# DSA scores by quarters: the mask inside the contraction for half of them, paired 64-row matmuls for the rest, and a mask written in two halves

## Chip, cores and metric

The kernel runs on all eight cores of one Trainium2 chip. Each core takes half of the query tiles of one of four sequences; the cores don't exchange data. The time is that of the slowest core, in microseconds on the device. One more execution, taken by the profiler, gives the rows shown below.

## What is computed

One decoder layer with two groups of attention heads that run side by side on the same normalised input: a native sparse attention group (compressed, selected and windowed keys) and a DSA group. Of the DSA group an indexer scores all keys, the 256 best keys of each query are kept, and the attention runs over those:

```python
score = where(key_pos <= t, sum_h relu(qi_h . ki) * wi_h, NEG)
_, idx = lax.top_k(score, topk)                  # topk = 256
s = einsum('btgrd,btgkd->btgrk', q_b, k[idx]) * ATTN_SCALE
p = masked_softmax(s, idx <= t)
o = einsum('btgrk,btgkd->btgrd', p, v[idx])
```

The two DSA key groups `g` have four query heads `r` each, of 64 dimensions `d`.

## The kernel before, in words

Each core first projects the keys of its whole sequence (some 250 us): `KT[128, 5, 4096]` holds transposed keys, slot 3 those of the DSA heads, group 0 on partitions 0 to 63 and group 1 on 64 to 127. Slots 0 and 1 hold selected keys in one half and, loaded from `eb`, a block indicator in the other. Then it goes through 16 query tiles, called blocks here, of 128 queries each. Block i sees 2i + 2 key tiles of 128 keys.

**The order of steps** is written out by hand (`STEPS`, `TURNS`). A block has 2i + 2 `dsa` steps, 2i + 2 `sel` steps, and then the one or two `cmp` and up to five `win` steps of the next block. A step is `qk` (scores of one key tile into one of two PSUM buffers `PP`), an exponential on ScalarE into `ET`, and `pv` (eight 65-column matmuls). TensorE issues the scores two turns ahead of `pv`. Into the DSA steps are put index products of the next block (`index_products`, two 64-row matmuls; ScalarE takes their relu into `RR`), and between steps stand pieces of other work (`FILL`): transposes, query and gate projections, and the output projection `out` of two blocks ago, which VectorE adds in `residual`.

**The DSA mask.** The kernel gathers no keys. It computes all scores and adds -30000 for keys below a threshold. VectorE makes the threshold per query: for block j it sums the relus into `SC` (`index_scores`), brackets the 256th largest value (`bracket`) and halves the bracket eleven times over all n = 256(j + 1) columns (`search_pass`). Then `mask_keys` writes `negd[queries, keys]`, 0 or -30000, in one instruction. In `qk` a DSA step takes four matmuls: for each group a 64-row one of keys against queries (`QdT`, 512 columns: four heads of 128 queries), and then a 128-row one of `negd` against four copies of the identity (`i4`), which adds the mask to the 512 columns.

**VectorE's loop** for block i: `residual(i-2)`, `global_factors(i-1)`, `select(i)` (the blocks that the selected branch keeps; TensorE waits for it at the piece `nsT`), `local_factors(i)`, and then `index_scores`, `bracket`, the search and `mask_keys` for block i + 1. The mask of block i + 1 is needed at its first DSA score. Block 15 has no search.

ScalarE, besides exponentials and relus, copies transposed tiles out of PSUM (`read_out_job`; `qT` with w = 1 is the one that writes `QdT`) and evicts the accumulators. GpSimd normalises and mixes. SP issues every DMA, in program order. All matmuls go through the helper at line 649.

Of the kernel before, what the change touches and what calls it, by code (L numbers as in the profile page):

```python
# [8 lines left out]
BF16 = mybir.dt.bfloat16  # L9
# [212 lines left out]
def build():  # L222
# [29 lines left out]
    with ExitStack() as es:  # L252
# [38 lines left out]
        with ExitStack() as es1:  # L291
# [11 lines left out]
            kst2 = [sbuf(es1, "kst2a%d" % k, [128, 8]) for k in range(2)]  # L303
            sbuf(es1, "apart", [128, 1344])
            rawT = sbuf(es1, "rawT", [128, 2, S_LEN], BF16)
# [24 lines left out]
        QnT = [sbuf(es, "QnT%d" % k, [128, 4, 128], BF16) for k in range(2)]  # L330
        QdT = [sbuf(es, "QdT%d" % k, [128, 4, 128], BF16) for k in range(2)]
        xh = sbuf(es, "xhb", [128, 2048], BF16)
# [19 lines left out]
        with ExitStack() as es2:  # L352
# [3 lines left out]
            RR += [junk8[:, k * 2048:(k + 1) * 2048].bitcast(BF16).rearrange("p (a b) -> p a b", b=512) for k in range(2)]  # L356
            negd = sbuf(es2, "negd", [128, S_LEN], BF16)
            xr = sbuf(es2, "xr", [128, 1024])
# [20 lines left out]

        QT = [QnT, QdT]  # L380
        WIDTH = {"cmp": 128, "sel": 65, "win": 65, "dsa": 65}
# [4 lines left out]
        d_e4 = sem("d_e4")  # L386
        d_csc = sem("d_csc")
        d_c1 = sem("d_c1")
        d_stgA = sem("d_stgA")
# [136 lines left out]
        def _(e):  # L526
# [94 lines left out]
            for n in range(N_LOOP + 6, N_ALL):  # L621
                stage_in(n)
            load_cs2(1)
            compressed_done(e)
            load_masks(0)
            e.dma_start(out=KT[0:64, 0, :], in_=eb_d[:, :]).then_inc(d_e4, 16)
            e.dma_start(out=KT[64:128, 1, :], in_=eb_d[:, :]).then_inc(d_e4, 16)
            load_residual(0)
            load_x2(2)
# [17 lines left out]
        def _(e):  # L647
# [185 lines left out]
            def qk(s):  # L833
# [11 lines left out]
                elif kind == "win":  # L845
                    keys, Q = KT[:, 2, ks], QnT[i % 2]
                    if kt == 0:
                        masks = [[(mab[:, 0:128], i4[:])] for _ in range(2)]
                    if kt in (2 * i - 3, 2 * i + 1):
                        masks = [m + [(winneg[:, kt == 2 * i + 1, :], i4[:])] for m in masks]  # L850
                elif kind == "dsa":
                    e.wait_ge(v_negd, i + 1)
                    e.wait_ge(a_F, READ["qT", i, 1])
                    keys, Q = KT[:, 3, ks], QdT[i % 2]
                    masks = [[(negd[:, ks], i4[:])]] * 2
                else:
                    e.wait_ge(d_e4, 32)
                    e.wait_ge(a_F, READ["nsT", i, 0])
                    for g in range(2):
                        if kt == 0:  # L860
                            masks[g].append((mab[:, 0:128], i4[:]))
                        if kt == 2 * i + 1:
                            masks[g].append((mab[:, 128:256], i4[:]))
                if t >= 2:
                    e.wait_ge(a_exp, t - 1)
                for g in range(2):
                    rows = slice(64 * g, 64 * g + 64)
# [65 lines left out]
        def _(e):  # L933
# [105 lines left out]
            def read_out_job(key):  # L1039
# [34 lines left out]
                elif kind == "qT":  # L1074
                    if j >= 2:
                        e.wait_ge(p_sc, TURN[END["dsa" if w else "win", j - 2] - 1] + 1)
                    act(QT[w][j % 2][:], T[:, 0:4, :], AF.Copy).then_inc(a_F, 1)
                elif kind == "mxT":
# [66 lines left out]
        def _(e):  # L1145
# [205 lines left out]
            def mask_keys(j):  # L1351
# [4 lines left out]
                e.wait_ge(p_sc, TURN[END["dsa", j - 1] - 1] + 1)  # L1356
                ts(negd[:, 0:n], SC[:, 0:n], thr[:, 3:4], NEGM, ALU.is_lt, ALU.mult).then_inc(v_negd, 1)

# [73 lines left out]
            compressed_done(e)  # L1432
            e.tensor_copy(out=negd[:, 0:256], in_=mab[:]).then_inc(v_negd, 1)
            for i in range(NQ):
# [297 lines left out]
```

## Time and profile before

| | |
|---|---|
| median of 3 runs | 1536.46 us (1536.45 to 1538.04) |
| the profiled execution | 1535.74 us |
| its span on the slowest core (7) | 1534.2 us |
| TensorE, matmuls | 1142.5 us busy, 74% |
| VectorE | 1140.4 us busy, 74% |
| ScalarE | 1117.6 us busy, 73% |
| GpSimd | 728.1 us busy, 47% |

The span runs from the first to the last instruction of a core. Busy time is the union of an engine's instructions; matmuls are pipelined, so the time of one includes latency that overlaps the next, and a busy TensorE need not be at its peak. "PEld" is TensorE's weight loads. In a timeline, what stands in brackets is how long the engine had been idle and whose instruction ended that.

### The profile page before, as it was taken

To read this page: it belongs to the slowest core of one execution; us is meant where nothing else is said; L and a number is where in the kernel's file an instruction comes from. 1 tells how busy PE (TensorE), PEld (TensorE's weight loads), DVE (VectorE), ACT (ScalarE), POOL (GpSimd) and SP (SyncE) were. 2 spreads that over 40 slices of the span, in tenths; PEclk is the share of its full clock that TensorE was granted. 3 is DMA by queue.
4 is the path that set the end of the run, shared out by engine and by line. 5 is a ranking of instruction groups with operands and counts; after the bars stand their busy time and mean duration, and the time that the engine had idled before them with its cause. 6 is when DMAs were issued, how large, how long until landed. Compare 5 with 4: busy or idle time off the path is not lost.

```text
span 1534.2 us, 35414 instructions; the slowest of 8 cores (1527.8 to 1534.2 us)
## 1 busy us (share of the span) xinstructions
PE 1142.5 (74%) x10724; PEld 605.9 (39%) x10724; DVE 1140.4 (74%) x1895; ACT 1117.6 (73%) x1434; POOL 728.1 (47%) x854
## 2 busy tenths in 40 slices
PE   2776666757677778787877787787878878878695
PEld 1454444423233333343434343443434434335353
DVE  2676665267587788888888899998979889789500
ACT  3777773457576777687787878787887887789685
POOL 2568754778776674654637163532505326020201
PEclk9899998878899899999999999999999999999898
DMA  7566654220011101101010101010000000000001
GB/s 222 163 167 179 184 151 127 72 62 6 15 47 47 47 1 34 47 2 47 2 47 2 47 2 47 1 46 2 17 31 2 31 18 2 32 1 2 29 2 42
DMA packets 37620, 77.54 MB, mean 51 GB/s; under 512 B 6848, under 2 KB 16064, under 8 KB 37056
## 3 DMA queue, kind: packets, MB, share of 16 engines
q1 hardware_dynamic: 37440, 75.27, 16.6%
q8 instruction: 97, 1.59, 0.4%
q14 instruction: 83, 0.68, 0.1%
HBM read 66.87 MB, written 8.39 MB: 49 GB/s over the span
## 4 chain that ended last, share of the span: by engine, by line
PE 36%; ACT 20%; DVE 15%; issue 13%; POOL 7%; DMA 6%; ACTq 1%; SPq 1%; DVEq 0%; POOLq 0%
PE p_pp L649 20%; ACT s_ET L935 11%; PE p_ff L649 9%; DVE s_junk L1344 6%; PE p_oo L649 5%; DMA s_wst<-wQ 3%; ACT s_junk L935 2%; ACT s_RR L935 2%; POOL s_ktmpb L1510 2%; DMA s_wst<-w 1%; POOL s_ktmp2a L1489 1%; DMA s_xta<-x_all 1%; POOL s_wQb L1482 1%; DVE s_kbufa L1149 1%; PE p_ff L652 1%
## 5 line engine op out<-in xcount | busy, mean ns | idle before, releaser
L935 ACT ACTIVATE s_ET<-p_pp 128x1024 bf16<-128x1024 f32 x644 | 641.3, 1027 | 118.5 <-PE p_pp L649 110.8
L1344 DVE TENSOR_SCALAR_CACHE_REDUCE s_junk<-s_SC,s_thr 128x512 uint8<-128x512 f32 (+14 forms) x165 | 429.7, 2604 | 18.0 <-DVE s_thr L1154 0.2
L649 PEld LDWEIGHTS p_oo<-s_Vaug,s_ET 128*128 128x128 bf16 x4960 | 230.9, 99 | 171.7 <-issue 64.1
L649 PE MATMUL p_oo<-s_Vaug,s_ET 128*128 128x65 bf16 x4960 | 261.1, 196 | 14.5 <-ACT s_OcmpA L935 6.0
L1510 POOL TENSOR_TENSOR s_OselA<-s_OselA,s_cfB 128x512 f32<-128x512 f32 x16 | 16.7, 1042 | 431.0 <-DVE s_SC L1149 294.3
L649 PE MATMUL p_pp<-s_QMT,s_KT 128*128 128x512 bf16 x544 | 166.7, 388 | 70.0 <-ACT s_ET L935 62.0
L649 PE MATMUL p_pp<-s_i,s_negd 128*128 128x512 bf16 x544 | 173.1, 401 | 0.0
L649 PE MATMUL p_ff<-s_wQb,s_xhb 128*128 128x512 bf16 (+1 forms) x640 | 150.5, 369 | 18.4 <-ACT s_xhb L935 12.9
L649 PE MATMUL p_pp<-s_QdT,s_KT 64*128 64x512 bf16 x544 | 112.1, 403 | 57.9 <-ACT s_ET L935 33.3
L1154 DVE TENSOR_SCALAR s_thr<-s_thr,s_widths 128x1 f32<-128x1 f32 x330 | 80.3, 243 | 36.6 <-DVE s_thr L1154 0.9
L1149 DVE TENSOR_TENSOR s_xr<-p_ff,s_xr 128x512 f32<-128x512 f32 x32 | 21.7, 687 | 107.7 <-PE p_ff L649 107.6
L649 PE MATMUL p_pp<-s_KT,s_QiT 64*128 64x512 bf16 (+1 forms) x284 | 55.5, 379 | 53.3 <-ACT s_ET L935 50.9
L1157 DVE SCALAR_TENSOR_TENSOR s_SC<-s_RR,s_wi,s_SC 128x512 f32<-128x512 bf16 (+1 forms) x108 | 80.7, 747 | 11.3
L1157 DVE SCALAR_TENSOR_TENSOR s_SC<-s_junk,s_wi,s_SC 128x512 f32<-128x512 bf16 (+1 forms) x105 | 76.5, 728 | 11.0
L1510 POOL TENSOR_TENSOR s_ktmpb<-s_ktmpb 128x256 f32<-128x256 f32 (+2 forms) x192 | 70.2, 366 | 27.5
L649 PEld LDWEIGHTS p_pp<-s_QMT,s_KT 128*128 128x128 bf16 x544 | 41.3, 98 | 105.9 <-issue 87.9
L649 PE MATMUL p_pp<-s_wKb,s_hTa 128*128 128x448 bf16 (+1 forms) x384 | 82.6, 370 | 0.0
L649 PEld LDWEIGHTS p_ff<-s_wQb,s_xhb 128*128 128x128 bf16 x640 | 55.9, 100 | 62.1 <-issue 24.2
L649 PE MATMUL p_ff<-s_wOb,s_mixT 128*128 128x512 bf16 x256 | 74.2, 423 | 1.4 <-ACT s_mixT L935 1.4
L649 PEld LDWEIGHTS p_pp<-s_QdT,s_KT 64*128 64x128 bf16 x544 | 30.7, 93 | 112.7 <-issue 105.7
L1488 POOL TENSOR_TENSOR s_ktmp2a<-s_kbufa,s_csa 128x256 f32<-128x256 f32 x32 | 37.8, 1181 | 74.0 <-DVE s_kbufa L1149 74.0
L935 ACT ACTIVATE s_RR<-p_pp 128x1024 bf16<-128x1024 f32 (+1 forms) x72 | 66.7, 977 | 0.6 <-issue 0.3
(184 smaller groups left out, 2113.6 us busy)
## 6 DMA issues: line engine op xcount, KB each, us to landing
s_xta<-x_all SPq DMA_DIRECT2D x32, 512.0 KB, 5.4
s_wst<-wQ SPq DMA_DIRECT2D x32, 291.5 KB, 4.6
s_wst<-w SPq DMA_DIRECT2D x32, 256.0 KB, 4.7
s_xt<-x_own SPq DMA_DIRECT2D x16, 512.0 KB, 3.6
s_xr<-x_own SPq DMA_DIRECT2D x16, 512.0 KB, 3.7
y<-s_xr SPq DMA_DIRECT2D x16, 512.0 KB, 2.7
s_wst<-wO SPq DMA_DIRECT2D x16, 256.0 KB, 3.9
s_csa<-cs_all SPq DMA_DIRECT2D x32, 64.0 KB, 2.6
```

The costliest lines, as they stand in the source:

```text
L649: return e.matmul(out, lhsT=lhsT, rhs=rhs, start=start, stop=stop, skip_group_check=True)
L652: return e.transpose(out=out, in_=in_, identity=ident)
L935: return e.activation(out=out, in_=in_, func=func, **kw)
L1149: return e.tensor_tensor(out=out, in0=in0, in1=in1, op=op)
L1154: return e.tensor_scalar(out=out, in0=in0, scalar1=s1, scalar2=s2, op0=op0, op1=op1)
L1157: return e.scalar_tensor_tensor(out=out, in0=in0, scalar=scalar, in1=in1, op0=op0, op1=op1)
L1344: e.tensor_scalar(out=junk8[:, 0:n], in0=SC[:, 0:n], scalar1=thr[:, 0:1], scalar2=None, op0=ALU.is_ge, op1=ALU.add, accum_out=thr[:, 1:2]) ...
L1482: e.tensor_scalar(out=dst, in0=wst[n % 3][:, 0:w], scalar1=ngain[:, row:row + 1], scalar2=None, op0=ALU.mult).then_inc(g_cast, 1)
L1488: e.tensor_tensor(out=ktmp2[:, 0:n, 0:32], in0=kb[:, 0:n, 32:64], in1=sA, op=ALU.mult)
L1489: return e.tensor_tensor(out=ktmp2[:, 0:n, 32:64], in0=kb[:, 0:n, 0:32], in1=sB, op=ALU.mult)
L1510: return e.tensor_tensor(out=out, in0=in0, in1=in1, op=op)
```

## The change

The mask and the keys share the partitions. A new tile `KB` takes the place of `negd`. Its upper half holds the keys of group 1, which SP copies there once; its lower half holds the mask of queries 0 to 63. The upper half of `KT`'s slot 3 then holds the mask of queries 64 to 127. `QdT` gets two parts: part 0 has group 0's queries below and the identity above, part 1 the identity below and group 1's queries above. So one 128-row matmul gives group 0's scores with the mask for queries 64 to 127, and another group 1's for queries 0 to 63, 256 columns each. The other two quarters take two 64-row matmuls each, keys and then mask, on the lower and the upper half in turn. A DSA step has six matmuls of 256 columns in place of four of 512. VectorE writes the mask in two instructions of 64 partitions, ScalarE writes `QdT` in two.

```diff
-            negd = sbuf(es2, "negd", [128, S_LEN], BF16)
+            KB = sbuf(es2, "KB", [128, S_LEN], BF16)
...
-        QdT = [sbuf(es, "QdT%d" % k, [128, 4, 128], BF16) for k in range(2)]
+        QdT = [sbuf(es, "QdT%d" % k, [128, 2, 4, 128], BF16) for k in range(2)]
...  SP, after load_cs2(1)
+            e.wait_ge(v_KT, NT)
+            e.wait_ge(p_hid, 2)
+            for c0, c1 in ((0, 512), (512, S_LEN)):
+                e.dma_start(out=KB[64:128, c0:c1], in_=KT[64:128, 3, c0:c1]).then_inc(d_KB, 16)
             compressed_done(e)
             load_masks(0)
             e.dma_start(out=KT[0:64, 0, :], in_=eb_d[:, :]).then_inc(d_e4, 16)
             e.dma_start(out=KT[64:128, 1, :], in_=eb_d[:, :]).then_inc(d_e4, 16)
+            for k in range(2):
+                e.dma_start(out=QdT[k][64:128, 0, :, :], in_=i4_d[64:128, :].rearrange("p (r q) -> p r q", q=128)).then_inc(d_eye, 16)
+                e.dma_start(out=QdT[k][0:64, 1, :, :], in_=i4_d[0:64, :].rearrange("p (r q) -> p r q", q=128)).then_inc(d_eye, 16)
...  TensorE, qk
                     e.wait_ge(v_negd, i + 1)
                     e.wait_ge(a_F, READ["qT", i, 1])
-                    keys, Q = KT[:, 3, ks], QdT[i % 2]
-                    masks = [[(negd[:, ks], i4[:])]] * 2
+                    e.wait_ge(d_eye, 64)
...
+                if kind == "dsa":
+                    Q = QdT[i % 2]
+                    part = [P[:, g, :].rearrange("p (r q) -> p r q", q=128) for g in range(2)]
+                    lo, hi = slice(0, 64), slice(64, 128)
+                    mm(part[0][:, :, hi], KT[:, 3, ks], Q[:, 0, :, hi], True, True)
+                    mm(part[1][:, :, lo], KB[:, ks], Q[:, 1, :, lo], True, True)
+                    mm(part[0][:, :, lo], KT[lo, 3, ks], Q[lo, 0, :, lo], False, False)
+                    mm(part[1][:, :, hi], KB[hi, ks], Q[hi, 1, :, hi], False, False)
+                    mm(part[0][:, :, lo], KB[lo, ks], Q[lo, 1, :, lo], False, True)
+                    m = mm(part[1][:, :, hi], KT[hi, 3, ks], Q[hi, 0, :, hi], False, True)
+                    m.then_inc(p_sc, 1)
+                    return
...  ScalarE, qT
-                    act(QT[w][j % 2][:], T[:, 0:4, :], AF.Copy).then_inc(a_F, 1)
+                    if w == 0:
+                        act(QnT[j % 2][:], T[:, 0:4, :], AF.Copy).then_inc(a_F, 1)
+                    else:
+                        act(QdT[j % 2][0:64, 0, :, :], T[0:64, 0:4, :], AF.Copy)
+                        act(QdT[j % 2][64:128, 1, :, :], T[64:128, 0:4, :], AF.Copy).then_inc(a_F, 1)
...  VectorE, mask_keys
-                ts(negd[:, 0:n], SC[:, 0:n], thr[:, 3:4], NEGM, ALU.is_lt, ALU.mult).then_inc(v_negd, 1)
+                if j == 1:
+                    e.wait_ge(d_KB, 32)
+                ts(KB[0:64, 0:n], SC[0:64, 0:n], thr[0:64, 3:4], NEGM, ALU.is_lt, ALU.mult)
+                ts(KT[64:128, 3, 0:n], SC[64:128, 0:n], thr[64:128, 3:4], NEGM, ALU.is_lt, ALU.mult).then_inc(v_negd, 1)
...  VectorE, ahead of the loop
-            e.tensor_copy(out=negd[:, 0:256], in_=mab[:]).then_inc(v_negd, 1)
+            e.wait_ge(d_KB, 32)
+            e.tensor_copy(out=KB[0:64, 0:256], in_=mab[0:64, :])
+            e.tensor_copy(out=KT[64:128, 3, 0:256], in_=mab[64:128, :]).then_inc(v_negd, 1)
```

A tile of the first phase is also made larger, which moves what lies behind it in memory, and two semaphores are added.

## Rows read from the trace of the kernel before

**Rows 1.** Cores: span and mean granted clock of the fastest and slowest.

```profile
core 4: 1527.8 us, clock 0.950
...
core 7: 1534.2 us, clock 0.943
```

**Rows 2.** The page, busy time of each engine (core 7, here and below).

```profile
PE 1142.5 (74%) x10724; PEld 605.9 (39%) x10724; DVE 1140.4 (74%) x1895; ACT 1117.6 (73%) x1434; POOL 728.1 (47%) x854
```

**Rows 3.** Busy time by stretch, blocks 12 and 14: PE, PEld, DVE, ACT, POOL, clock, DMA.

```profile
1125.40:1224.60 99.20, 78.61 (x773) 40.44 (x772) 87.88 (x113) 81.73 (x93) 35.44 (x45) 0.98 0.06 19
...
1331.00:1435.00 104.00, 81.48 (x818) 41.66 (x816) 93.22 (x110) 87.03 (x92) 8.65 (x8) 0.96 0.04 13
```

**Rows 4.** Waits of VectorE, 640 to 1440 us: total, times, longest.

```profile
DVE s_xr L1149 <- PE p_ff L649: 16.5, 7, 5.0
DVE s_SC L1153 <- ACT s_junk L935: 3.4, 4, 1.8
```

**Rows 5.** Timeline of VectorE, boundary of blocks 12 and 13: start, length, instruction.

```profile
1217.56 2.09 DVE L1154 TENSOR_SCALAR s_negd<-s_SC,s_thr 128x3584 bf16<-128x3584 f32 x1 [0.18 <-DVE s_thr L1149]
1219.57 0.68 DVE L1149 TENSOR_TENSOR s_xr<-p_ff,s_xr 128x512 f32<-128x512 f32 x1
1223.27 0.69 DVE L1149 TENSOR_TENSOR s_xr<-p_ff,s_xr 128x512 f32<-128x512 f32 x1 [3.02 <-PE p_ff L649]
```

**Rows 6.** Timeline of TensorE: first DSA scores of blocks 0, 7, 15; selection.

```profile
315.36 0.39 PE L649 MATMUL p_pp<-s_QdT,s_KT 64*128 64x512 bf16 x2
...
710.18 0.39 PE L649 MATMUL p_pp<-s_QdT,s_KT 64*128 64x512 bf16 x2 [0.75 <-DVE s_negd L1154]
...
1434.98 0.61 PE L649 MATMUL p_pp<-s_QdT,s_KT 64*128 64x512 bf16 x2 [5.74 <-DVE s_negd L1154]
...
1443.82 0.61 PE L652 MATMUL p_ff<-s_i,s_QM 128*128 128x128 bf16 x8 [1.89 <-DVE s_QM L1154]
```

**Rows 7.** Timeline of TensorE, a plain DSA step of block 15.

```profile
1456.07 0.39 PE L649 MATMUL p_pp<-s_QdT,s_KT 64*128 64x512 bf16 x2
1456.40 0.61 PE L649 MATMUL p_pp<-s_i,s_negd 128*128 128x512 bf16 x2
1456.84 0.41 PE L649 MATMUL p_oo<-s_Vaug,s_ET 128*128 128x65 bf16 x8
1457.18 0.39 PE L649 MATMUL p_pp<-s_QdT,s_KT 64*128 64x512 bf16 x2
```

**Rows 8.** Timeline of ScalarE, block 15: ten DSA steps, then eight selected steps.

```profile
1452.65 11.13 ACT L935 ACTIVATE s_ET<-p_pp 128x1024 bf16<-128x1024 f32 x10 [0.31 <-PE p_pp L649]
...
1484.00 7.76 ACT L935 ACTIVATE s_ET<-p_pp 128x1024 bf16<-128x1024 f32 x8
```

**Rows 9.** Timeline of TensorE, end of the compression MLP at 2.4 GHz.

```profile
296.64 2.25 PE L649 MATMUL p_pp<-s_rawT,s_wKb 64*128 64x255 bf16 x38
```

**Rows 10.** Groups of VectorE, the masks: smallest, largest, all; those after 570 us.

```profile
L1154 DVE TENSOR_SCALAR s_negd<-s_SC,s_thr 128x512 bf16<-128x512 f32 x1 | 0.5, 489 | 0.2 <-DVE s_thr L1149 0.2
...
L1154 DVE TENSOR_SCALAR s_negd<-s_SC,s_thr 128x4096 bf16<-128x4096 f32 x1 | 2.4, 2353 | 0.2 <-DVE s_thr L1149 0.2
...
L1154 DVE TENSOR_SCALAR s_negd<-s_SC,s_thr 128x512 bf16<-128x512 f32 (+14 forms) x15 | 23.6, 1571 | 2.6 <-DVE s_thr L1149 2.5 <-PE p_pp L649 0.2
...
L1154 DVE TENSOR_SCALAR s_negd<-s_SC,s_thr 128x1536 bf16<-128x1536 f32 (+10 forms) x11 | 20.0, 1821 | 1.9 <-DVE s_thr L1149 1.8 <-PE p_pp L649 0.2
```

**Rows 11.** Waits of VectorE, 360 to 500 us.

```profile
DVE s_xr L1149 <- PE p_ff L649: 12.4, 3, 7.0
```

**Rows 12.** Timeline of SP: loads ahead of block 0.

```profile
302.74 0.33 SPq L594 DMA_DIRECT2D s_cmpneg<-cmpneg  x1
...
303.58 0.91 SPq L626 DMA_DIRECT2D s_KT<-eb  x1
```

**Rows 13.** Groups of ScalarE: the copy of the DSA queries.

```profile
L935 ACT ACTIVATE s_QdT<-p_ff 128x512 bf16<-128x512 bf16 x16 | 9.9, 616 | 2.1 <-PE p_ff L652 2.1
```

**Rows 14.** Busy time of the last DSA stretch, columns as in rows 3.

```profile
1443.82:1480.50 36.68, 34.26 (x361) 18.20 (x362) 0.86 (x2) 30.24 (x31) 3.22 (x3) 1.00 0.01 2
```

More of the change, by code:

```diff
@@ L303, in build @@
             kst2 = [sbuf(es1, "kst2a%d" % k, [128, 8]) for k in range(2)]
-            sbuf(es1, "apart", [128, 1344])
+            sbuf(es1, "apart", [128, 1632])
             rawT = sbuf(es1, "rawT", [128, 2, S_LEN], BF16)
@@ L378, in build @@
             cfB = sbuf(es2, "cfB", [128, 16])
-        QT = [QnT, QdT]
         WIDTH = {"cmp": 128, "sel": 65, "win": 65, "dsa": 65}
@@ L387, in build @@
         d_csc = sem("d_csc")
+        d_eye = sem("d_eye")
+        d_KB = sem("d_KB")
         d_c1 = sem("d_c1")
```

## The prediction

> **What bounds the kernel now.** I read the cores first: all eight run the same program in 1527.8 to 1534.2 us, so one core stands for all; the rows are of core 7, the slowest [rows 1]. On the page no engine is full: TensorE, VectorE and ScalarE are each busy for 73 to 74% of the span [rows 2]. An average like this names no bound, so I cut the span at the first DSA score of each block (a block is one of the 16 query tiles). There VectorE is the fullest engine: 87.88 of 99.20 us in block 12, 93.22 of 104.00 in block 14 [rows 3]. What is left to it in such a block is mostly the 0.1 us between two instructions that depend on each other.
>
> The waits say how much room it has. Between 640 and 1440 us VectorE waited 16.5 us for TensorE (seven times, always `residual`, for an output projection) and 3.4 us for ScalarE's relus; nothing else is above 2 us [rows 4]. One such wait is drawn out in the timeline: the mask is written by 1219.65, the first half of the residual follows, and the second waits 3.02 us for TensorE [rows 5]. The other way round, TensorE waits for a mask at two block boundaries, 0.75 and 5.74 us [rows 6]. So the blocks from 5 to 14 are two chains of nearly equal length that wait for each other at the boundary: VectorE's search and mask for the next block, and the TensorE/ScalarE loop over the DSA, selected and local steps. Block 15 has no search: there TensorE and ScalarE alone set the time.
>
> **Part 1: the score step on TensorE.** In a run of plain DSA steps the starts read: 64-row pair 1456.07, mask pair 1456.40, P times V 1456.84, next pair 1457.18: 1.11 us a step [rows 7], and ScalarE's exponentials go at that pace, 11.13 us for ten [rows 8]. The pair of 64-row matmuls runs side by side: both are through in 0.39 us, which is one 512-column stream (0.21) and 0.17 to 0.18 of latency; the two 128-row mask matmuls take 0.60, two streams. Pair to mask is 0.33, a stream and 0.11 of change-over from 64 to 128 rows; about the same lies behind P times V. So a step is 0.21 + 0.11 + 0.43 + 0.24 + 0.12 = 1.11.
>
> The change makes of this two 128-row matmuls of 256 columns and two pairs of 64-row ones of 256. The page has no 128-row matmul of 256 columns; half of the 512-column stream is 0.11, two of them 0.22. The nearest row for the pairs is the compression MLP: 38 matmuls of 64 rows and 255 columns in 2.25 us, less 0.27 for the last one's latency, are 0.11 a pair, weight loads included [rows 9]. Change-overs stay two a step, as the new step begins in 128 rows behind P times V and ends in 64. New step: 0.03 + 0.22 + 0.11 + 0.22 + 0.11 + 0.24 = 0.93, so 0.18 to 0.20 less. Bounds: 0.21 less where everything streams; nothing less where the four 64-row matmuls go one behind the other (0.44 in place of 0.22); 0.2 more where a 256-column output with gaps costs what a 512-column one does. I take 0.18, as the MLP's row has the same shape.
>
> ScalarE is next: exponentials that never wait go at 7.76 us for eight, 0.97 each [rows 8]. So a plain step falls from 1.11 to 0.97 at best; the loop over two score buffers leaves about 1.0. I count 0.12 to 0.14 a step.
>
> **Part 2: the mask on VectorE.** One write on 128 partitions becomes two on 64. The time goes by the columns: 489 ns at 512, 2353 at 4096, 0.52 ns a column and 0.22 fixed; all 15 come to 23.6 us [rows 10]. No VectorE row has fewer than 128 partitions, so the second half is bounded by nothing added (each half at half price) and by 23.6 us (each at full price). I take the full price, because columns are what the rows follow. Two independent VectorE instructions overlap by 0.08 us (the mask starts at 1217.56 and takes 2.09, yet the residual starts at 1219.57 [rows 5]). By the Trainium skill, "VectorE: DVE Perf Modes", section "Two Vector instructions with no wait between them", an instruction that starts in another partition quadrant than the last is held until all earlier ones have finished, so this overlap would be lost at the second half; by that the sum below would be some 1 to 2 us higher.
>
> **What reaches the end, 570 to 1440 us.** Eleven masks fall there, 20.0 us [rows 10], doubled: +20.0 on VectorE's chain. Against it VectorE gives up its waits for TensorE, as TensorE comes early: the longest waits, 3 to 5 us, follow blocks 11 to 13, where 24 to 28 steps at 0.12 are 2.9 to 3.4 us, and the longer mask takes another 2. All 16.5 go, and some 2 of the 3.4 for relus. That leaves 20.0 - 16.5 - 2.0 = **+1.5 us**: VectorE becomes the bound at nearly every boundary, and TensorE's saving of 210 steps (38 us) turns into waiting for the mask. What is queued behind TensorE's wait (the last two window steps' P times V, the DSA steps) costs nothing unless it is late for VectorE, which waits for nothing of it but the residual's half. The pair behind the wait of 5.74 us took 0.61 in place of 0.39 [rows 6, 7]: TensorE comes back at 1.2 GHz. Longer waits bring that to more blocks, but VectorE then has the selection to do, which needs nothing of those steps, so I price it at nothing.
>
> **Before 570 us.** Blocks 0 to 4 have 30 steps; the four masks, 23.6 - 20.0 = 3.6 us [rows 10], lie under 12.4 us of VectorE's waits for TensorE there [rows 11]. I take **-1.2**, half of what 20 of these steps save.
>
> **Start.** SP gets two copies of KT's upper half into KB and four small loads of the identity. The copies stand ahead of the mask loads that are issued at 302.74, the four behind the loads of `eb` at 303.58 [rows 12]; the first DSA score is at 315.36 [rows 6]. The first load of `eb` took 0.91 us to issue and is eight times as large as one of the identity's, so all four are issued and landed well inside the 11 us; behind them stand only the loads of block 0's residual and block 2's x. New waits: VectorE's for KB, ahead of the first mask copy, with the selection of block 0 behind it, which can't start before ScalarE has evicted the compressed step; TensorE's for the identity, ahead of the first DSA score, with all of its stream behind it. If that cover were gone, the mask loads would come 1 us later, and the first compressed scores with them. **+0.4.** The query copy on ScalarE becomes two of 64 partitions: at most 16 x 616 ns more, 9.9 us [rows 13], in blocks where ScalarE idles for 17 us [rows 3]: nothing; block 15 has none.
>
> **Block 15.** Until 1443.82 TensorE waits for VectorE's selection [rows 6]. From there to 1480.50 are 28 steps, 36.68 us with ScalarE busy for 30.24 [rows 14]. 28 x 0.14 = 3.9, and a little more where an output projection stands between: **-4.2**; bounds 0 and 6.4.
>
> **Sum.** +1.5 - 1.2 + 0.4 - 4.2 = -3.5. The profiled execution, 1535.74, becomes 1532.2; the median of the runs stands 0.7 above it, so **1533.0**.
>
> **Rivals.** *The step gets no shorter* (the second pair's weights wait for the first pair, or the pairs don't run together). TensorE then keeps its lateness, and each mask is paid except where VectorE waits anyway: boundary by boundary about 12 of 20.0 are covered, so +8, and block 15 gives nothing: 1545. It decides where a step saves less than 0.05 us. The MLP's row speaks against it; for it, six weight loads in place of four.
>
> *The halves cost half*: nothing is added to VectorE. Then its waits are pure gain, with TensorE's share of the rest about -16, block 15 -4.2, the early blocks -1.2: 1515. Against it: the price by columns.
>
> *Outputs with gaps*: each output is four runs of 64 columns in a bank. Every row here writes whole runs, so no row excludes it; against it, a run of 64 columns is as long as the 65 columns that each P times V matmul writes at full pace [rows 7]. At the price of 512 columns a step costs 0.2 more; 272 steps are 57 us, of which ScalarE-bound stretches hide a third: 1575. "PSUM — Partial Sum Buffer", section "Specifications (TRN2)" of the Trainium skill, says that any non-contiguous pattern slows matmuls significantly, with lines of 8 bytes.
>
> **Chances.** My case 0.58, between 1527 and 1538; no shorter step 0.20 (1541 to 1549); half price 0.13 (1512 to 1524); gaps 0.07; the rest is spread. 0.2% is 3.1 us, about what tells a change from none here; my case lies across that line, 0.33 to 0.25. Faster 0.46, same 0.27, slower 0.27. Eight in ten: 1519 to 1547.
>
> **What would show it.** Plain DSA steps 0.97 to 1.02 apart in block 15, the six matmuls of a step in 0.73 from the first one's start to the last one's end, in place of 0.94; two masks in a row of equal length, together twice the old; VectorE's waits for TensorE between 640 and 1440 nearly gone, and TensorE's for the mask, 6.5 us, grown to 20 or more; block 14's boundary moved by 0 to 3 us. I am wrong if the four 64-row matmuls start one behind the other, if a half mask takes half, or if VectorE's other instructions between two boundaries change length.

## The result and the profile after

The changed kernel takes 1560.24 us (median of 4 runs, 1557.04 to 1573.67) against 1536.87 for the kernel before: a ratio of 1.0161, 95% interval 1.0141 to 1.0180, or 24 us slower. The forecast was 1533.0, inside 1519 to 1547. Executions in which the cores of one half of the chip ran over 1% longer at a lower granted clock are left out of every ratio. The profiled execution took 1558.8 us; its cores, fastest and slowest [rows 1 for before]:

```profile
core 0: 1545.8 us, clock 0.876
...
core 4: 1557.2 us, clock 0.864
```

The last column, the granted clock, is the first thing to read. In the profiled execution of the kernel before, all eight cores were granted 0.93 to 0.95 of TensorE's full clock; all eight are granted 0.86 to 0.89 now. The rows below are of core 4, the page's core. The first DSA scores of blocks 0, 5 and 15, in the timeline of TensorE:

```profile
317.14 0.27 PE L657 MATMUL p_pp<-s_QdT,s_KT 128*128 128x256 bf16 x1
...
585.81 0.27 PE L657 MATMUL p_pp<-s_QdT,s_KT 128*128 128x256 bf16 x1 [0.75 <-DVE s_KT L1177]
...
1459.67 0.37 PE L657 MATMUL p_pp<-s_QdT,s_KT 128*128 128x256 bf16 x1 [7.68 <-DVE s_KT L1177]
```

Before, block 0 began at 315.36 and block 15 at 1434.98 [rows 6], block 5 at 578.63. So between these two cores the change cost 2 us ahead of block 0, 5 us in blocks 0 to 4 and **17.5 us in blocks 5 to 14**; block 15 and what follows it gave back 1.7 (97.5 us in place of 99.2). The cores differ by a few us; in the medians over all eight, used from the experiments on, these are 0, 8, 14.9 and -1.5 us.

**The step itself is as short as forecast.** A pair of plain DSA steps in block 15, TensorE's timeline:

```profile
1482.57 0.27 PE L657 MATMUL p_pp<-s_QdT,s_KT 128*128 128x256 bf16 x1
1482.68 0.27 PE L657 MATMUL p_pp<-s_QdT,s_KB 128*128 128x256 bf16 x1
1482.88 0.28 PE L657 MATMUL p_pp<-s_QdT,s_KT 64*128 64x256 bf16 x1
1482.88 0.39 PE L657 MATMUL p_pp<-s_QdT,s_KB 64*128 64x256 bf16 x2
1483.01 0.27 PE L657 MATMUL p_pp<-s_QdT,s_KT 64*128 64x256 bf16 x1
1483.21 0.42 PE L657 MATMUL p_oo<-s_Vaug,s_ET 128*128 128x65 bf16 x8
1483.68 0.27 PE L657 MATMUL p_pp<-s_QdT,s_KT 128*128 128x256 bf16 x1
...
1484.60 0.27 PE L657 MATMUL p_pp<-s_QdT,s_KT 128*128 128x256 bf16 x1
```

The second 128-row matmul starts 0.11 behind the first, the 64-row ones run in pairs 0.13 apart, and the six are through 0.71 us after the first one's start (0.94 before). Steps start 1.11 and 0.92 apart in turn, 1.02 in the mean; ScalarE's exponentials stand end to end here, seven in 7.11 us, so ScalarE now sets the pace. Outputs in four runs of 64 columns cost nothing extra: 0.11 us for 256 columns is half of the 0.21 for 512.

**The masks are as dear as forecast**: two groups of eleven between 580 and 1460 us, together 39.9 us where there were 20.0 [rows 10], and the halves of one mask stand end to end, with the residual behind them (groups, then VectorE's timeline at the end of block 12):

```profile
L1177 DVE TENSOR_SCALAR s_KT<-s_SC,s_thr 64x1536 bf16<-64x1536 f32 (+10 forms) x11 | 20.0, 1817 | 0.2
L1177 DVE TENSOR_SCALAR s_KB<-s_SC,s_thr 64x1536 bf16<-64x1536 f32 (+10 forms) x11 | 19.9, 1806 | 1.9 <-DVE s_thr L1172 1.9
```

```profile
1234.67 2.08 DVE L1177 TENSOR_SCALAR s_KB<-s_SC,s_thr 64x3584 bf16<-64x3584 f32 x1 [0.18 <-DVE s_thr L1172]
1236.76 2.09 DVE L1177 TENSOR_SCALAR s_KT<-s_SC,s_thr 64x3584 bf16<-64x3584 f32 x1
1238.88 0.69 DVE L1172 TENSOR_TENSOR s_xr<-p_ff,s_xr 128x512 f32<-128x512 f32 x1
...
1241.66 0.69 DVE L1172 TENSOR_TENSOR s_xr<-p_ff,s_xr 128x512 f32<-128x512 f32 x1 [2.10 <-PE p_ff L657]
```

The 0.08 us of overlap between mask and residual [rows 5] is gone, as the rule of the Trainium skill, "VectorE: DVE Perf Modes", section "Two Vector instructions with no wait between them", has it; the trace agrees.

**TensorE did not come early enough.** The last row above shows VectorE still waiting for an output projection, 2.10 us where it was 3.02 [rows 5]. VectorE's waits between 657 and 1460 us, and TensorE's for the mask:

```profile
DVE s_SC L1176 <- ACT s_junk L954: 8.9, 8, 2.3
DVE s_xr L1172 <- PE p_ff L657: 7.7, 4, 3.7
DVE s_SC L1176 <- ACT s_RR L954: 4.4, 7, 1.7
...
PE p_pp L657 <- DVE s_KT L1177: 13.4, 4, 7.7
```

The waits for TensorE fell from 16.5 to 7.7 [rows 4], but those for ScalarE's relus, which read TensorE's index products, rose from 3.4 to 13.3 (8.9 and 4.4). VectorE waits as long as before, 21.0 us against 19.9, and has 20 us more to do.

Why TensorE is late shows in the DSA stage of block 13, cut where the clock changes. First the kernel before (the stage's first 5.1 us, the next 10.3, and the whole of it), then the changed one; columns as in rows 3:

```profile
1224.60:1229.70 5.10, 3.84 (x41) 1.81 (x38) 4.13 (x7) 4.43 (x6) 1.99 (x1) 1.00 0.52 153
1229.70:1240.00 10.30, 7.79 (x70) 3.31 (x68) 8.99 (x24) 9.29 (x10) 0.00 (x0) 1.00 0.12 40
1224.60:1281.10 56.50, 43.17 (x412) 20.55 (x410) 49.98 (x77) 46.02 (x53) 15.32 (x16) 1.00 0.07 22
```

```profile
1242.90:1248.00 5.10, 3.69 (x48) 1.74 (x44) 4.41 (x9) 4.81 (x6) 2.09 (x1) 1.00 0.53 178
1248.00:1258.30 10.30, 9.34 (x77) 3.92 (x76) 8.14 (x23) 8.66 (x9) 0.00 (x0) 0.50 0.08 25
...
1242.90:1303.00 60.10, 48.49 (x471) 23.10 (x468) 52.18 (x77) 47.40 (x55) 15.30 (x16) 0.72 0.06 21
```

The stage runs at 2.4 GHz all through before and at 1.2 GHz for more than half of its time after (granted share 0.72). No wait at the boundary stands ahead of the fall: the stage began without one, TensorE was busy for 3.69 of the 5.1 us (3.84 before), and its longest idle piece there was 0.44 us; one of 0.72 us begins at the fall itself. The length of a single idle piece does not explain it, as the kernel before kept the full clock through longer ones in the same stage:

```profile
1230.80 0.39 PE L649 MATMUL p_pp<-s_KT,s_QiT 64*128 64x512 bf16 x2 [0.94 <-ACT s_ET L935]
```

At 1.2 GHz a step's scores take 1.15 us, more than the old ones took at 2.4 (the changed kernel again):

```profile
1248.73 0.61 PE L657 MATMUL p_pp<-s_KT,s_QiT 64*128 64x512 bf16 x2 [0.72 <-ACT s_ET L954]
1249.27 0.62 PE L657 MATMUL p_oo<-s_Vaug,s_ET 128*128 128x65 bf16 x8
1249.71 0.40 PE L657 MATMUL p_pp<-s_QdT,s_KT 128*128 128x256 bf16 x1
1249.90 0.42 PE L657 MATMUL p_pp<-s_QdT,s_KB 128*128 128x256 bf16 x1
1250.26 0.39 PE L657 MATMUL p_pp<-s_QdT,s_KT 64*128 64x256 bf16 x1
1250.26 0.60 PE L657 MATMUL p_pp<-s_QdT,s_KB 64*128 64x256 bf16 x2
```

### The profile page after: what moved, and what is told of

Read it like the earlier page. It is cut to its first block, busy times and chain, and to the rows that moved or that the text cites. A ratio compares the mean times of both kernels' runs of the same rounds, so it can differ in the third digit from the quotient of the medians.

```text
span 1557.2 us, 36816 instructions; the slowest of 8 cores (1545.8 to 1557.2 us)
## 1 busy us (share of the span) xinstructions
PE 1177.2 (76%) x11268; PEld 626.4 (40%) x11268; DVE 1161.0 (75%) x1911; ACT 1130.8 (73%) x1450; POOL 732.8 (47%) x854
## 4 chain that ended last, share of the span: by engine, by line
PE 35%; ACT 19%; DVE 19%; issue 13%; POOL 7%; DMA 5%; ACTq 1%; DVEq 1%; SPq 1%; POOLq 0%
PE p_pp L657 18%; ACT s_ET L954 11%; PE p_ff L657 9%; DVE s_junk L1367 8%; PE p_oo L657 6%; DMA s_wst<-wQ 2%; ACT s_junk L954 2%; ACT s_RR L954 2%; PE p_ff L660 2%; POOL s_ktmpb L1538 2%; DMA s_xta<-x_all 1%; DVE s_SC L1180 1%; DVE s_thr L1177 1%; POOL s_ktmp2a L1517 1%; POOL s_wQb L1510 1%
## 5 line engine op out<-in xcount | busy, mean ns | idle before, releaser
L657 PE MATMUL p_oo<-s_Vaug,s_ET 128*128 128x65 bf16 x4960 | 279.6, 203 | 16.2 <-ACT s_OwinA L954 7.5
L657 PE MATMUL p_pp<-s_QdT,s_KT 64*128 64x256 bf16 (+1 forms) x816 | 216.1, 325 | 68.1 <-ACT s_ET L954 37.3
L657 PE MATMUL p_pp<-s_QdT,s_KB 64*128 64x256 bf16 (+1 forms) x816 | 201.6, 329 | 0.0
L657 PE MATMUL p_ff<-s_wQb,s_xhb 128*128 128x512 bf16 (+1 forms) x640 | 156.1, 380 | 18.9 <-ACT s_xhb L954 13.2
L657 PEld LDWEIGHTS p_pp<-s_QdT,s_KT 64*128 64x128 bf16 (+1 forms) x816 | 61.8, 102 | 180.6 <-issue 177.8
L657 PE MATMUL p_pp<-s_KT,s_QiT 64*128 64x512 bf16 (+1 forms) x284 | 66.3, 455 | 45.7 <-ACT s_ET L954 35.4
L657 PE MATMUL p_pp<-s_wKb,s_hTa 128*128 128x448 bf16 (+1 forms) x384 | 98.3, 420 | 0.0
```

Of the source, the lines that this page charges most:

```text
L657: return e.matmul(out, lhsT=lhsT, rhs=rhs, start=start, stop=stop, skip_group_check=True)
```

## The experiments

Two theories stood at the start. *Clock*: the shorter scores leave TensorE so much idle time between ScalarE's turns that its granted clock falls inside the DSA stages, and the step's gain is lost. *Masks*: VectorE's chain alone sets the end, whatever TensorE does. A third, *copy* (the query copy in two halves costs time on ScalarE), came out of the first four runs. The table has, for one profiled execution of each kernel, medians over the eight cores: the stretch from block 5's first DSA score to block 15's, the DSA stages in it (first DSA score to first selected score) with the clock granted in them, the part of these stages behind the last index products (a sum of medians by block), and the selected stages of blocks 0 to 4, in us. The ratio is that of the timed runs to the kernel before, with its 95% interval.

| kernel | ratio | blocks 5-14 | DSA stages | clock | plain part | sel. 0-4 |
|---|---|---|---|---|---|---|
| before | 1 | 856.4 | 425.2 | 0.98 | 202.4 | 53.6 |
| after | 1.0161 (1.0141-1.0180) | 871.2 | 436.1 | 0.82 | 213.1 | 58.1 |
| e1 mask halves | 1.0074 (1.0047-1.0101) | 863.0 | 427.7 | 0.97 | 200.1 | 54.4 |
| e2 second half left out | 1.0077 (1.0051-1.0102) | 865.5 | 435.5 | 0.82 | 212.4 | 56.8 |
| e3 scores refilled | 1.0154 (1.0107-1.0202) | 871.2 | 437.3 | 0.97 | 211.0 | 58.4 |
| e4 quarter masks | 1.0070 (1.0043-1.0098) | 863.6 | 431.2 | 0.87 | 202.5 | 53.9 |
| e5 copy halves | 1.0119 (1.0102-1.0136) | 864.0 | 435.9 | 0.96 | 211.8 | 58.2 |
| e14 the same again | 1.0127 (1.0067-1.0186) | 862.9 | 433.7 | 0.97 | 210.6 | 58.9 |
| e6 scores alone | 1.0042 (1.0021-1.0064) | 855.2 | 424.6 | 0.84 | 206.0 | 53.8 |
| e7 before again | one run | 854.9 | 424.8 | 0.98 | 201.5 | 52.8 |
| e8 quarters refilled | 1.0045 (1.0014-1.0075) | 856.6 | 427.0 | 0.98 | 202.4 | 54.2 |
| e11 after, one copy | 1.0097 (1.0059-1.0135) | 867.7 | 429.4 | 0.81 | 203.8 | 54.6 |
| e13 before, filled | 0.9974 (0.9960-0.9988) | 851.1 | 421.0 | 1.00 | 198.9 | 54.3 |
| e9 quarters, filled | **0.9910** (0.9878-0.9942) | 841.6 | 406.9 | 0.99 | 192.8 | 53.8 |
| e12 scores alone, filled | 0.9885 (0.9856-0.9915) | 838.6 | 399.4 | 0.97 | 189.8 | 52.6 |
| e10 after, filled | 1.0037 (1.0009-1.0066) | 856.4 | 412.8 | 0.93 | 199.0 | 58.4 |
| e15 after, filled, one copy | 1.0045 (1.0031-1.0059) | 856.3 | 407.2 | 0.93 | 191.1 | 53.8 |

**e1, the mask alone.** On the kernel before:

```diff
-ts(negd[:, 0:n], SC[:, 0:n], thr[:, 3:4], NEGM, ALU.is_lt, ALU.mult).then_inc(v_negd, 1)
+ts(negd[0:64, 0:n], SC[0:64, 0:n], thr[0:64, 3:4], NEGM, ALU.is_lt, ALU.mult)
+ts(negd[64:128, 0:n], SC[64:128, 0:n], thr[64:128, 3:4], NEGM, ALU.is_lt, ALU.mult).then_inc(v_negd, 1)
```

> The kernel before with one edit: VectorE writes the DSA mask in two halves of 64 partitions (into the old tile); TensorE's instructions are the old ones. Theory 'clock' (the changed scores leave TensorE idle enough for its granted clock to fall inside the DSA stages, so TensorE gives nothing back and the doubled mask is only part of the loss): here the DSA stages of blocks 5 to 15 keep a granted clock of 0.93 to 1.00, and part of the 18.8 us of added mask lies under VectorE's old waits for TensorE: +8 to +14, 1545 to 1551 us. Rival 'masks' (VectorE's chain alone sets the end and the clock costs nothing): the whole loss is here, +19 to +24, 1556 to 1561 us.

Measured: +0.74%, 11 us; clock 0.97. Just under half of the loss, as *clock* had it; *masks* alone falls.

**e2, the new scores at the old mask price.** On the changed kernel:

```diff
-ts(KB[0:64, 0:n], ...)
-ts(KT[64:128, 3, 0:n], ...).then_inc(v_negd, 1)
+ts(KB[0:64, 0:n], ...).then_inc(v_negd, 1)
```

> The changed kernel without the second half of the mask: VectorE writes only the half of queries 0 to 63 in blocks 1 to 15, so the mask of queries 64 to 127 is left out of the computation there. The price of the mask on VectorE is then the old one, and TensorE's new score step stands alone. Theory 'clock': the granted clock of the DSA stages falls as in the changed kernel (0.71 to 0.94 in blocks 5 to 15), TensorE is no earlier at the boundaries, 1531 to 1543 us, about the kernel before. Rival 'masks': TensorE comes early, VectorE's waits of 18.7 us for the output projections go, block 15 gives 2 to 4: 1513 to 1522 us.

Measured: +0.77%, 12 us: slower than the kernel before with nothing added to VectorE. *Masks* falls again, but this is 6 us more than *clock* had allowed.

**e3, the work put back.** On the changed kernel:

```diff
 mm(part[0][:, :, hi], KT[:, 3, ks], Q[:, 0, :, hi], True, True)
 mm(part[1][:, :, lo], KB[:, ks], Q[:, 1, :, lo], True, True)
+mm(part[0][:, :, hi], KT[:, 3, ks], Q[:, 0, :, hi], True, True)
+mm(part[1][:, :, lo], KB[:, ks], Q[:, 1, :, lo], True, True)
```

> The changed kernel with the two 128-row score matmuls of each DSA step issued twice (the second overwrites the first), which puts back 0.22 us of TensorE work at 2.4 GHz, about what the change took out. Theory 'clock': the granted clock of the DSA stages comes back to 0.93 or more, and the time falls although TensorE has more to do: 1543 to 1553 us, as the mask halves alone. Rival 'masks': 1558 to 1570 us; more work can't help, and block 15 gets 3 to 6 us longer.

Measured: the clock came back to 0.97 as expected, the time did not: 1.0154, 1561 us, as the change itself and inside the range of *masks*. This run alone would have spoken for *masks*; e1 and e2 had already ruled that out as the whole. With 0.22 us more in each of 272 steps nothing got slower, so the clock had cost about what the shorter step gave; but with the old step's length and the old clock the kernel should have stood where e1 does. Its plain part, 211.0 against e1's 200.1, says where it doesn't: something that the change adds there is neither clock nor mask.

**e4, a shorter step and nothing else.** On the kernel before, the mask matmuls in quarters, with no second write on VectorE and no second query copy:

```diff
-masks = [[(negd[:, ks], i4[:])]] * 2
...
+mm(part[0][:, :, lo], negd[lo, ks], eye[lo, :, lo], False, False)
+mm(part[1][:, :, hi], negd[hi, ks], eye[hi, :, hi], False, False)
+mm(part[0][:, :, hi], negd[:, ks], eye[:, :, hi], False, True)
+mm(part[1][:, :, lo], negd[:, ks], eye[:, :, lo], False, True)
```

> The kernel before with its mask matmuls cut into quarters: two as a pair of 64-row, 256-column matmuls with the identity, two as 128-row, 256-column ones; VectorE writes the old mask in one instruction. A step loses 0.11 us of TensorE at 2.4 GHz, half of what the change took out, and VectorE gets nothing more to do. Theory 'clock': the granted clock of the DSA stages falls to somewhere between the two kernels (0.80 to 0.97), and the time stays within 5 us of the kernel before, 1532 to 1542 us. Rival 'masks' (the clock costs nothing): TensorE comes earlier, 1522 to 1530 us.

Measured: +0.70%, 11 us slower, though no engine has more to do and TensorE has 0.11 us less in each step. The direction is that of *clock* (0.87), the size above its range. Its DSA stage of block 13:

```profile
1232.70:1292.70 60.00, 48.03 (x466) 22.22 (x466) 51.33 (x77) 46.45 (x53) 15.19 (x16) 0.80 0.06 21
```

**e5 and e14, the query copy alone.** On the kernel before, run twice:

```diff
-act(QT[w][j % 2][:], T[:, 0:4, :], AF.Copy).then_inc(a_F, 1)
+act(QdT[j % 2][0:64, :, :], T[0:64, 0:4, :], AF.Copy)
+act(QdT[j % 2][64:128, :, :], T[64:128, 0:4, :], AF.Copy).then_inc(a_F, 1)
```

(for the DSA queries; the others are copied as before.)

> The kernel before with one edit: ScalarE copies the DSA queries of a block in two instructions of 64 partitions in place of one of 128 (592 ns each in the changed kernel, 616 for the old one). Theory 'copy' (in the part of a DSA stage that has no index products TensorE and ScalarE wait for each other in turn, so 0.6 us more on ScalarE is paid at nearly every block): +6 to +10, 1544 to 1548 us, and that part of the DSA stages of blocks 5 to 14, 202 us in all before, becomes 208 to 212. Rival, the prediction's own price (the copy lies in ScalarE's idle time): within 2 us of the kernel before, 1536 to 1540.

> The query copy in halves on the kernel before once more, unchanged: its first run gave +18.3 us, while the DSA stages of blocks 5 to 14 grew by 9.4 us and leaving the copy out of the changed kernel gave 5 to 6 us. Copy as a part of 0.6 to 0.9 us a block: +6 to +12, 1543 to 1549 us. If the first run holds: +16 or more, 1553 us or more, and the copy costs more alone than inside the change.

Measured: +1.19% and +1.27%, 18 and 20 us, above the range of *copy*. The second is less sure than its ratio: of the five executions in it four took 1550 to 1553 us, 13 to 16 above the kernel before, and one 1573. The plain part, 211.8 and 210.6, is inside *copy*'s range. ScalarE's timeline in block 12 shows the mechanism, the kernel before first:

```profile
1157.48 0.59 ACT L935 ACTIVATE s_QnT<-p_ff 128x512 bf16<-128x512 bf16 x1
1157.96 1.03 ACT L935 ACTIVATE s_ET<-p_pp 128x1024 bf16<-128x1024 f32 x1
1158.86 0.62 ACT L935 ACTIVATE s_QdT<-p_ff 128x512 bf16<-128x512 bf16 x1
1159.34 1.98 ACT L935 ACTIVATE s_ET<-p_pp 128x1024 bf16<-128x1024 f32 x2
1162.26 1.02 ACT L935 ACTIVATE s_xhb<-p_ff 128x1024 bf16<-128x1024 bf16 x1 [0.95 <-PE p_ff L652]
```

```profile
1168.64 0.59 ACT L935 ACTIVATE s_QnT<-p_ff 128x512 bf16<-128x512 bf16 x1
1169.12 1.03 ACT L935 ACTIVATE s_ET<-p_pp 128x1024 bf16<-128x1024 f32 x1
1170.02 1.20 ACT L935 ACTIVATE s_QdT<-p_ff 64x512 bf16<-64x512 bf16 x2
1171.24 1.94 ACT L935 ACTIVATE s_ET<-p_pp 128x1024 bf16<-128x1024 f32 x2
1174.13 1.02 ACT L935 ACTIVATE s_xhb<-p_ff 128x1024 bf16<-128x1024 bf16 x1 [0.95 <-PE p_ff L652]
```

From the first copy to the transposes' eviction are 4.78 us before and 5.49 here: the 0.6 us of the second half (1.20 less 0.62) is paid in full. ScalarE's idle 0.95 us stands behind it, not under it, and is as long in both: there ScalarE waits for TensorE's transposes. A little earlier TensorE waits for ScalarE (the kernel before):

```profile
1159.13 0.39 PE L649 MATMUL p_pp<-s_QdT,s_KT 64*128 64x512 bf16 x2 [1.02 <-ACT s_ET L935]
```

So the two engines wait for each other in turn. The plain part grew by 8 to 10 us, the selected stages of blocks 0 to 4 by 5; in the table the six kernels with two copies have 56.8 to 58.9 us there, all others 52.6 to 54.6. Why the timed ratio is a few us above these stages' sum stays open.

**e6, the scores alone.** e2 without the second copy from block 2 on:

```diff
-act(QdT[j % 2][0:64, 0, :, :], T[0:64, 0:4, :], AF.Copy)
-act(QdT[j % 2][64:128, 1, :, :], T[64:128, 0:4, :], AF.Copy).then_inc(a_F, 1)
+m = act(QdT[j % 2][0:64, 0, :, :], T[0:64, 0:4, :], AF.Copy)
+if j < 2:
+    m = act(QdT[j % 2][64:128, 1, :, :], T[64:128, 0:4, :], AF.Copy)
+m.then_inc(a_F, 1)
```

> The changed kernel without the second half of the mask (blocks 1 to 15) and without the second query copy (blocks 2 to 15): the mask of queries 64 to 127 and the queries of the second key group are left out of the computation there. What is left of the change is TensorE's new score step, the loads at the start and their waits. Theory 'copy and clock': the copy's 6 to 10 us go, the clock of the DSA stages stays low (0.78 to 0.88), what it costs eats the shorter step: 1538 to 1545 us. Rival 'clock alone' (the copy costs nothing): 1549 to 1553 us as with the copy. Rival 'prediction' (the shorter step pays where VectorE gets nothing more to do): 1513 to 1522 us.

Measured: +0.42%, 6 us, clock 0.84: *copy and clock*. The shorter step without the mask's and the copy's cost gives nothing.

**e7, the kernel before again.**

> The kernel before, unchanged, for its profile on this chip: how far blocks 0 to 4 (259 us in the profile before, 264 to 267 in the four kernels run so far) and the DSA stages move between two executions of one kernel. If the early blocks take 262 or more here too, that difference belongs to no edit; if 259 or less, all of these edits cost something there.

Measured: 262.6 us for blocks 0 to 4, the median of the cores, where the profile before has 259.3 and the changed kernel 267.3; blocks 5 to 14 within 1.5. So of the change's 8 us in the early blocks some 3 are no more than the difference between two executions.

**e8, e4 with its work put back.** One of e4's 128-row mask quarters issued twice:

```diff
+mm(part[0][:, :, hi], negd[:, ks], eye[:, :, hi], False, False)
 mm(part[0][:, :, hi], negd[:, ks], eye[:, :, hi], False, True)
```

> The kernel before with its mask matmuls cut into quarters, and one of the 128-row quarters issued twice (the mask counts twice in that quarter, which changes no weight of the softmax): TensorE's step has its old length again. Theory 'clock' (the quartered step lost time, though no engine had more to do, because the granted clock of its DSA stages fell to 0.87): the clock comes back to 0.94 to 0.98, and with more work the kernel is faster than without: 1536 to 1543 us. Rival 'form' (256-column or 64-row matmuls cost more in themselves): 1548 us or more.

Measured: the clock is back at 0.98 and blocks 5 to 14 at 856.6 us in place of e4's 863.6, with more work. The timed ratio, 1.0045 or 1544 us, lies between the ranges of *clock* and *form*, and its interval overlaps e4's: the stages speak for *clock*, the time alone decides nothing.

**e9, e13, e10, e12: the clock held by filler.** Each got one matmul that nothing reads, ahead of each pair of index products between two DSA steps, where TensorE mostly waits for ScalarE anyway; e9 on e4, e13 on the kernel before, e10 on the changed kernel, e12 on e6:

```diff
+last = [None]
...
 if TURNS[t][0] == "idx":
+    if last[0] is not None and STEPS[last[0]][0] == "dsa" and STEPS[last[0] + 1][0] == "dsa":
+        mm(OO[:, 1, 260:512], i4[:, 0:128], i4[:, 0:252], False, False)
     index_products(t)
...
 pv(turn[1])
+last[0] = turn[1]
```

> The kernel with quartered mask matmuls (the run before this one of that form: 0.7% slower than the kernel before, granted clock 0.87 in the DSA stages) with TensorE kept busy where it waits for ScalarE's relus: ahead of each pair of index products in a DSA stage one 128-row matmul of 252 columns (0.11 us at 2.4 GHz) goes into columns of a PSUM bank that nothing reads. Theory 'clock': the clock of the DSA stages comes back to 0.95 or more without a longer plain step (1.00 in place of 1.11 us), so the shorter step now pays: 1524 to 1533 us, faster than the kernel before. Rival 'form or order' (the quartered step loses for another reason): still slower than the kernel before, 1545 us or more.

> The kernel before with nothing but the filler: one 128-row matmul of 252 columns ahead of each pair of index products in a DSA stage. Theory 'clock': the DSA stages of this kernel have a clock of 0.98 as it is, and its plain step stays at 1.11 us, so there is little to win: 1534 to 1540 us, and the gain of the quartered kernel with filler (1526 against 1539) comes from its shorter step, which pays once the clock holds. Rival 'filler alone': 1531 us or less, as the filler then does it without any shorter step.

> The changed kernel with the same filler: one 128-row matmul of 252 columns ahead of each pair of index products in a DSA stage. Theory 'clock, copy and masks': the clock of the DSA stages goes from 0.82 to 0.95 or more, the shorter step pays at last, the copy and the masks are still there: 1545 to 1553 us. If the clock costs nothing, or the filler's own time eats it: 1558 us or more.

> The new scores without the second half of the mask and without the second query copy (both left out of the computation as in the run of the scores alone, which took 0.4% more than the kernel before at a clock of 0.84 in the DSA stages), with the filler of 252 columns ahead of the index products. Theory 'clock': with the clock at 0.95 or more the shorter step pays what the prediction counted on: 1518 to 1530 us. If the clock is not what eats the shorter step: 1538 us or more.

Measured: e9 0.9910, 14 us **faster** than the kernel before, where the same kernel without filler was 11 slower; e13 0.9974, so 4 us of that are the filler's own and the rest is the shorter step; e12 0.9885, 18 us faster, where it was 6 slower; e10 1.0037, 19 us back, a little better than expected, though its clock came to 0.93 and not to 0.95. In e9 the filler is the third and the fifth row; behind the fifth TensorE still waits 0.62 us for ScalarE. The DSA stage of block 13 keeps the full clock; TensorE's timeline, then the stage's row:

```profile
1222.31 0.39 PE L649 MATMUL p_pp<-s_QdT,s_KT 64*128 64x512 bf16 x2 [0.41 <-ACT s_junk L947]
1222.53 0.61 PE L649 MATMUL p_pp<-s_i,s_negd 64*128 64x256 bf16 x4
1222.97 0.27 PE L649 MATMUL p_oo<-s_i 128*128 128x252 bf16 x1
1223.23 0.39 PE L649 MATMUL p_pp<-s_KT,s_QiT 64*128 64x512 bf16 x2
1223.55 0.28 PE L649 MATMUL p_oo<-s_i 128*128 128x252 bf16 x1
1224.46 0.39 PE L649 MATMUL p_pp<-s_KT,s_QiT 64*128 64x512 bf16 x2 [0.62 <-ACT s_ET L947]
```

```profile
1218.50:1272.90 54.40, 42.44 (x481) 22.26 (x480) 47.98 (x72) 45.88 (x53) 13.97 (x16) 1.00 0.07 23
```

This is the causal test: e9 has all of e4's work and more, and takes 25 us less; *form or order* falls with it.

**e11, the changed kernel with one copy**, the edit of e6 with both mask halves kept.

> The changed kernel without the second query copy in blocks 2 to 15 (the queries of the second key group are left out of the computation there); masks in two halves as in the changed kernel. If the costs of the copy and of the masks add (8 to 9 us for the copy in blocks 5 to 14, as from the two single edits), the time is 1548 to 1553 us. If the longer mask hides the copy (both delay the same boundary): 1557 us or more.

Measured: 1.0097, 1554 us, at the top of the range for costs that add; by the timed ratios the copy is worth 10 us inside the change (1.0161 less 1.0097), or 5 without the second mask half (e2 less e6). The profiled executions order the two the other way: in blocks 5 to 14 they have 3.5 us (871.2 less 867.7), not the 8 to 9 expected, and 10.3 us (865.5 less 855.2). So the size of this cost is known to several us only.

**e15, filler and one copy**, e10 with the edit of e6.

> The changed kernel with the filler ahead of the index products and without the second query copy in blocks 2 to 15 (the queries of the second key group are left out of the computation there); the mask is written in two halves as in the changed kernel. This is the change with the two costs taken out that the prediction had at nothing, and with its mask still paid. If these two are all that the prediction missed, its own sum of -3.5 us should come out: 1530 to 1538 us, a ratio of 0.994 to 1.000. If something else is missing, more than 1541 us.

Measured: 1.0045, 1545 us: missed, and no better than e10 with both copies, so by its own terms something else was missing too. VectorE's and TensorE's waits in blocks 5 to 14 of its slowest core say why the copy gave nothing:

```profile
DVE s_SC L1183 <- ACT s_junk L959: 7.2, 4, 2.4
DVE s_xr L1179 <- PE p_ff L657: 3.8, 2, 2.0
...
PE p_pp L657 <- DVE s_KT L1184: 19.8, 5, 10.6
```

TensorE is early now: between 578 and 1450 us it waits 19.8 us for the mask, at five block boundaries (6.5 us at two in the kernel before), and VectorE waits for an output projection only twice, 3.8 us. The DSA stages got 5.6 us shorter against e10 (407.2 for 412.8), and blocks 5 to 14 did not (856.3 for 856.4): where VectorE's chain is the late one, a copy on the other chain is hidden. Against e12 the second half of the mask costs 17.7 us in blocks 5 to 14, nearly all of its length. So in these blocks the costs do not simply add: each is paid where its own chain is the late one.

## Why the prediction was wrong

**The step that failed** is the one on the clock. The prediction saw 1.2 GHz only behind a wait at a boundary ("Longer waits bring that to more blocks ... so I price it at nothing") and had TensorE come early by 0.12 us a step. Shortening the step itself took the clock from 0.98 to 0.82 in the DSA stages, and the 38 us that it counted as saved on TensorE came to nothing (e6: blocks 5 to 14 at 855.2 against 856.4; with the clock held, e12: 838.6). The Trainium skill, "TensorE: Matmul & The Clock Gate", section "A second HAM failure mode: psum-queue depth-cycling", describes matmul groups with short idle pieces between them whose clock swings between its two levels. The rows of block 13 agree, with a granted share of 1.00 and then of 0.50 in one stage; the prediction had no rival of this kind.

**From 570 to 1440 us** it had +20.0 - 16.5 - 2.0 = +1.5; the cores' median is +14.9. The +20.0 held. The -16.5 and -2.0 did not: VectorE's waits for TensorE and for relus were 19.9 us and are 21.0, and TensorE's for the mask, forecast at 20 or more, are 13.4. With the clock held, most of the term comes back: e10 and e15 have 856.4 and 856.3 us there, the old time with the doubled mask paid. Part of that is the filler's own, which takes the kernel before to 851.1 (e13); against it they are 5 us longer, where the forecast had 1.5.

**The query copy** was put at nothing, since ScalarE idles for 17 us of a block. That is a block's average; the copy stands where TensorE waits for ScalarE. It is worth some 3 to 10 us in the change (e11, e2 less e6), and nothing measurable once VectorE is the late chain (e15 against e10). So it is the second step that failed, and in the changed kernel it matters because the first one did.

**Before 570 us** the forecast was -1.2. Measured, in the cores' median, are 267.3 us for blocks 0 to 4 against 259.3 and 262.6 in the two executions of the kernel before, 5 to 8 more; 4 to 5 of it lie in the selected stages and are gone there without the second copy, yet e15 still takes 266.0, 3 to 7 more than these two. That remainder was not traced; e15 missed its range by 7.

**Block 15** was to give 4.2 and gave 1.5 (97.7 us against 99.2): on core 4 its earlier steps ran at 1.2 GHz, where the kernel before had 2.4 from 1443.82 on [rows 14], and the later ones at 2.4, at the forecast pace:

```profile
1466.50:1476.70 10.20, 7.87 (x72) 4.49 (x72) 1.73 (x12) 5.07 (x6) 3.90 (x4) 0.50 0.01 5
1476.70:1503.20 26.50, 25.21 (x349) 13.11 (x346) 0.69 (x1) 24.15 (x26) 0.00 (x0) 1.00 0.01 3
```

**What held**: the step (1.02 us, scores in 0.71 for a forecast 0.73), the price of the halves, the start (block 0 begins at 316.3 in the median of the cores, as before), and the rejection of the price for gaps. The Trainium skill, "PSUM — Partial Sum Buffer", section "Specifications (TRN2)", says that any non-contiguous pattern slows matmuls significantly; for these outputs the trace disagrees, 0.11 us for 256 columns in four runs, and the measurement decides.

**The rivals.** *Step no shorter* forecast +8 from another mechanism: its boundary count, 12 of 20 us of mask covered by TensorE's lateness, is near what e1 shows (+6.6 in blocks 5 to 14). *Halves at half price* and *gaps* did not happen.

## What to carry to other kernels

An edit that takes work out of TensorE in a loop paced by another engine may take the clock with it: look at the granted clock of that stage first, and if it falls, put a matmul that nothing reads where TensorE waits anyway (here the quartered kernel went from 1.0070 to 0.9910). Price an extra instruction by the waits around the place where it stands, not by its engine's idle share of the block. Where two chains meet at a boundary, take each edit's cost on its own chain and then the later one: here single edits that cost 11, 18 and 6 us alone (e1, e5, e6) made 24 together.

## What the runs showed of the hardware

TensorE's clock fell to 1.2 GHz inside a stage with no idle piece over 0.44 us in the 5.1 us ahead of the fall, while the kernel before kept 2.4 GHz through pieces of 0.94 us (block 13). One 252-column matmul ahead of most pairs of index products raised the granted clock from 0.87 to 0.99 (e4, e9). Outputs in four runs of 64 columns go at the pace of whole ones, 0.11 us for 256. Halving the partitions saves almost nothing: a mask of 3584 columns took 2.08 us on 64 partitions and 2.09 on 128 on VectorE, and two query copies of 64 partitions took 1.20 us on ScalarE where one of 128 took 0.62.
